# Reordered start, first output-projection tile and attention opening in an encoder block with a mixture of experts

**Profiler page.** One profiled execution on the slowest core, in us unless ns is written; L12 is line 12 of the kernel. 1 busy time (PEld: TensorE's weight loads), 2 busy tenths in 40 slices (PEclk: granted clock), 3 DMA queues, 4 the chain that ended last, 5 costly groups with the idle time before them and its releaser, 6 DMA issues.

```text
span 1182.9 us, 15278 instructions
## 1 busy us (share of the span) xinstructions
PE 1099.4 (93%) x5116; PEld 880.9 (74%) x5116; DVE 848.3 (72%) x1086; ACT 572.4 (48%) x730; POOL 319.2 (27%) x323
## 2 busy tenths in 40 slices
PE   5999999999997788899999899998999999999896
PEld 4988888887664556676688788887788888787784
DVE  4438999996346567666557645676999999797794
ACT  4531112122346554345423222225888888787883
POOL 3010000002083541000000000012457767665652
PEclk9999999999999998999999999998999999999998
DMA  6021123332100001000493235565999999898972
GB/s 242 1 55 38 50 89 97 98 106 90 45 35 19 1 1 36 1 1 1 121 324 88 59 117 212 204 208 185 322 355 322 315 317 308 299 320 283 325 244 34
DMA packets 115458, 176.46 MB, mean 149 GB/s; under 512 B 12331, under 2 KB 62678, under 8 KB 115414
## 3 DMA queue, kind: packets, MB, share of 16 engines
q1 hardware_dynamic: 102614, 150.69, 38.4%
q0 software_dynamic: 10432, 16.81, 6.0%
q10 hardware_dynamic: 2368, 8.41, 1.8%
HBM read 161.18 MB, written 35.65 MB: 166 GB/s over the span
## 4 chain that ended last, share of the span: by engine, by line
PE 46%; DVE 6%; DMA 6%; ACT 2%; issue 1%; ACTq 0%; DVEq 0%; POOL 0%; POOLq 0%; SPq 0%
PE pb L1573 11%; PE pb L1575 11%; PE pb L1574 11%; DMA wed_raw<-in_w_e_down 6%; PE pb L1739 4%; PE pb L1880 2%; PE pb L1803 1%; PE pb L1671 1%; PE pb L1727 1%; PE pb L1728 1%; PE pb L1726 1%; DVE prob_sums L1306 1%; ACT wgu_hi L986 1%; PE pb L1794 1%; PE pb L1866 1%
## 5 line engine op out<-in xcount | busy, mean ns | idle before, releaser
L1498 DVE TENSOR_TENSOR wgu_lo<-wgu_raw,wgu_hi 128x2048 fp32r<-128x2048 f32 x72 | 165.0, 2293 | 36.6 <-ACT wgu_hi L986 36.5
L1124 DVE SCALAR_TENSOR_TENSOR cv<-up,dwc,cv 128x1024 f32<-128x1024 f32 x120 | 154.1, 1284 | 3.7
L1573 PE MATMUL pb<-hT_hi,ws_hi 128*128 128x512 f32 x384 | 155.3, 404 | 1.3 <-ACT lnr L867 1.3
L986 ACT ACTIVATE wgu_hi<-wgu_raw 128x2048 fp32r (+1 forms) x72 | 137.8, 1916 | 31.2 <-DMA out<-x 13.5
L1575 PE MATMUL pb<-hT_hi,ws_lo 128*128 128x512 f32 x384 | 149.8, 390 | 0.0
L1574 PE MATMUL pb<-hT_lo,ws_hi 128*128 128x512 f32 x384 | 149.7, 390 | 0.0
L1573 PE MATMUL pb<-wgu_hi,hgT_hi 128*128 128x512 f32 x288 | 116.9, 406 | 1.9 <-DVE hgT_lo L1502 1.9
L1575 PE MATMUL pb<-wgu_hi,hgT_lo 128*128 128x512 f32 x288 | 113.0, 392 | 0.0
L1574 PE MATMUL pb<-wgu_lo,hgT_hi 128*128 128x512 f32 x288 | 112.4, 390 | 0.0
L726 POOL DMA_INDIRECT out<-yb,rcol x36 | 72.0, 2000 | 109.4 <-ACT yb L1047 55.4
L618 POOL TENSOR_SCALAR rs<-ss 128x1 f32<-128x1 f32 x16 | 4.2, 264 | 324.4 <-ACT h2T L946 297.5
(11 more groups left out here) (318 smaller groups left out, 2537.0 us busy)
## 6 DMA issues: line engine op xcount, KB each, us to landing
wgu_raw<-in_w_e_gate SPq DMA_DIRECT2D x32, 1024.0 KB, 8.1
wgu_raw<-in_w_e_up SPq DMA_DIRECT2D x32, 1024.0 KB, 18.4
wed_raw<-in_w_e_down SPq DMA_DIRECT2D x32, 1024.0 KB, 20.1
ws_raw<-in_w_in SPq DMA_DIRECT2D x24, 512.0 KB, 3.9
gates_kept<-gring ACTq DMA_DIRECT2D x16, 512.0 KB, 2.6
gates<-gates_kept SPq DMA_DIRECT2D x16, 512.0 KB, 7.2
xs<-in_x SPq DMA_DIRECT2D x8, 512.0 KB, 8.7
wout<-in_w_out SPq DMA_DIRECT2D x1, 4096.0 KB, 12.9
```

Source lines behind the costliest of these rows:

```text
L986: a.activation(wgu_hi[q % 2][:, :, ks, :], raw, ACT.Copy).then_inc(gu_hi, 1)
L1124: i = v.scalar_tensor_tensor(out=cv[:, c, :], in0=src, scalar=w, in1=cv[:, c, :], op0=ALU.mult, op1=ALU.add)
L1498: v.tensor_tensor(wgu_lo[q % 2][:, :, ks, :], wgu_raw[:, bass.ds((e + (SLOTS - 1)) % SLOTS, 1), :, ks, :].rearrange("p o g k f -> p (o g) ...
L1573: t_.matmul(out, w(0), m(0), start=start, stop=False)
```

**Timings so far.**

| what | value |
|---|---|
| time, median of 3 runs | 1184.67 us (1183.99 to 1185.15) |
| profiled execution, its span | 1182.9 us |
| PE busy | 1099.4 us (93%) |
| DVE / ACT / POOL busy | 848.3 / 572.4 / 319.2 us |
| first product with `wdn` | at 21.12 us |
| first key transposes of the attention | at 367.44 us |
| first product with W_out | at 667.55 us |

**Computes.**

```
h = rms(x, g_mix)
q_down, kv_down, k_rope, conv_in, gate_logits = split(h @ w_in)
q, k, v from rms(q_down) @ w_uq and rms(kv_down) @ w_ukv     # 8 heads
attn = softmax(q k^T / sqrt(96), masked by chunks of 64) v    # q, k RMS-normed and rotated
y_a = attn @ w_o_mla
y_b = silu(layer_norm(depthwise_conv(glu(conv_in)))) @ w_conv_out
merged = sigmoid(gA) * y_a + sigmoid(gB) * y_b
x = x + merged @ w_out
x = x + MoE(rms(x, g_ffn))   # 4 groups x 8 experts, top group, then top 2 experts
```

**Change tried.** Three joints are written in another order; no result is computed differently.

**Start.** The gain g_mix gets a semaphore of its own (`gain_in`) and PE transposes it before anything else (into bank 7); DVE copies only these eight columns ahead of the products with the gain. The products of tiles 0 and 1 and the low half of tile 0 stand ahead of the split of `wdn` on DVE, the high half of tile 0 ahead of the copies of `wdn` on ACT; POOL does its slices of `wdn` behind tile 1's root, not tile 2's. PE transposes tiles 0 and 1, runs eight fillers, and then transposes tile j + 1 (not j + 2) ahead of the products of tile j, nothing ahead of tile 0. The other small vectors are transposed behind tile 0's products and copied behind the product of tile 2.

**First tile of W_out.** ACT makes the high halves of W_out's slices 2 and 3 ahead of the last slice of `merged`, DVE the low half of slice 2 ahead of it. For tile 0, PE first runs five slices for both halves of the columns, then the last three for each.

**Opening.** The evaluation of the last gate moves on ACT from the end of the units into the list, ahead of `q0` of tile 4; PE waits at the list's start only for the gate before, and for the last one at its end. In the list `mT` of head 0 and the first two maxima of head 1 stand ahead of `q1`. At the end of the W_out stage, 11 of 28 fillers become three of 512 columns.

The diff, cut:

```diff
         OPENING = (keys(0) + [("qT", 0), ("ks", 3)] + keys(1) + [("qT", 1)] + keys(2) + [("qT", 2)] + keys(3) + [("qdT", GT)] + pieces(0)
-                   + [("q0", GT), ("q1", GT)] + pieces(1)[0:2] + [("mT", 0)] + pieces(1)[2:4] + [("kv0", GT), ("kv1", GT)])
+                   + [("q0", GT), ("mT", 0)] + pieces(1)[0:2] + [("q1", GT)] + pieces(1)[2:4] + [("kv0", GT), ("kv1", GT)])
...
                 rstd(rs1[:, j:j + 1], ss1[:, j:j + 1], D, mhalf[:, 0, 0:1]).then_inc(s_rs, 1)
-                if j == 2:
+                if j == 1:
                     pool.wait_ge(dn_hi, 2)
                     g.tensor_tensor(wdn[1][:, LO_SPLIT:KD, :], wdn_raw[:, LO_SPLIT:KD, :], wdn[0][:, LO_SPLIT:KD, :].bitcast(F32), ALU.subtract).then_inc(dn_lo2, 1)
...
-            for row, src, n in SMALL_VECS[:4]:
+            act.dma_start(vecs[V_GM:V_GM + KD, :], g_mix[0].rearrange("(a p) -> a p", p=P)).then_inc(gain_in, 16)
+            for row, src, n in SMALL_VECS[1:4]:
                 act.dma_start(vecs[row:row + n, :], src[0].rearrange("(a p) -> a p", p=P)).then_inc(small_in, 16)
...
+            def half_one(j):
+                act.wait_ge(s_hp, j + 1)
+                a.activation(hT[0][:, :, j * P:(j + 1) * P], hp[:, j % 2, :, :], ACT.Copy).then_inc(s_hi, 1)
+
             sumsq(0)
             sumsq(1)
+            half_one(0)
             act.wait_ge(wdn_in, 16)
             for ks in (slice(0, LO_SPLIT), slice(LO_SPLIT, KD)):
                 a.activation(wdn[0][:, ks, :], wdn_raw[:, ks, :], ACT.Copy).then_inc(dn_hi, 1)
+            half_one(1)
             sumsq(2)
             for j in range(NTILE):
-                act.wait_ge(s_hp, j + 1)
-                a.activation(hT[0][:, :, j * P:(j + 1) * P], hp[:, j % 2, :, :], ACT.Copy).then_inc(s_hi, 1)
+                if j >= 2:
+                    half_one(j)
...
+            def gate_out_of(u):
+                c = u - GLU_UNITS
+                if c == 0:
+                    act.wait_ge(u_ev, GLU_UNITS)
+                if c >= 2:
+                    act.wait_ge(gate_out[c % 2], 16 * (c // 2))
+                a.activation(gring[:, c % 2, :], banks(2 * (u % 2) + 2, 2), ACT.Sigmoid, bias=vcol[:, V_BG + c:V_BG + c + 1]).then_inc(u_ev, 1)
+                act.wait_ge(u_ev, u + 1)
+                act.dma_start(gates_d[c], gring[:, c % 2, :]).then_inc(gate_out[c % 2], 16)
...
+                elif u < IN_UNITS - 1:
+                    gate_out_of(u)
...
+                if (kind, t) == ("q0", GT):
+                    gate_out_of(IN_UNITS - 1)
...
+                if c == OUT_UNITS - 1:
+                    wout_half(2)
+                    wout_half(3)
...
-            row_scale(0)
-            row_scale(1)
-            dve.wait_ge(consts, 1)
-            dve.wait_ge(small_in, 16 * 13)
-            link(v.tensor_copy(posf[:, :], posi[:, :]))
-            v.tensor_copy(posf[:, :], posf[:, :]).then_inc(vec_c, 1)
-            dve.wait_ge(dn_hi, 1)
-            v.tensor_tensor(wdn[1][:, 0:LO_SPLIT, :], wdn_raw[:, 0:LO_SPLIT, :], wdn[0][:, 0:LO_SPLIT, :].bitcast(F32), ALU.subtract).then_inc(dn_lo, 1)
-            dve.wait_ge(vec_t, 1)
-            v.tensor_copy(vcol[:, 0:NV], pb[:, 6, 0:NV])
-            v.tensor_copy(dwc[:, :], pb[:, 6, 64:64 + TAPS * NC])
-            link(v.tensor_copy(posc[:, :], pb[:, 6, 256:256 + NTILE]))
-
-            v.memset(vcol[NOPE:P, V_NQ:V_NQ + 2], 1.0)
-            v.tensor_scalar(vcol[0:NOPE, V_NQ:V_NQ + 1], vcol[0:NOPE, V_NQ:V_NQ + 1], QK ** -0.5, None, ALU.mult)
-
...
-            for j in range(NTILE):
+            def vectors_out():
+                dve.wait_ge(vec_t, 2)
...
+            row_scale(0)
+            row_scale(1)
+            dve.wait_ge(vec_t, 1)
+            link(v.tensor_copy(vcol[:, V_GM:V_GM + KD], pb[:, 7, 0:KD]))
+            product(0)
+            product(1)
+            lo_half(0)
+            dve.wait_ge(consts, 2)
+            dve.wait_ge(small_in, 16 * 12)
+            link(v.tensor_copy(posf[:, :], posi[:, :]))
+            v.tensor_copy(posf[:, :], posf[:, :]).then_inc(vec_c, 1)
+            dve.wait_ge(dn_hi, 1)
+            v.tensor_tensor(wdn[1][:, 0:LO_SPLIT, :], wdn_raw[:, 0:LO_SPLIT, :], wdn[0][:, 0:LO_SPLIT, :].bitcast(F32), ALU.subtract).then_inc(dn_lo, 1)
+            lo_half(1)
+            row_scale(2)
+            row_scale(3)
+            for j in range(2, NTILE):
+                product(j)
+                if j == 2:
+                    vectors_out()
                 if j + 2 < NTILE:
                     row_scale(j + 2)
                 lo_half(j)
...
+                if c == OUT_UNITS - 1:
+                    wout_rest(2, 7)
...
+            pe.wait_ge(consts, 1)
+            pe.wait_ge(gain_in, 16)
+            t_.transpose(pb[:, 7, 0:KD], vecs[V_GM:V_GM + KD, :], ident[0:KD, 0:KD]).then_inc(vec_t, 1)
             scaled_T(0)
-            pe.wait_ge(consts, 1)
-            pe.wait_ge(small_in, 16 * 13)
-            pe.wait_ge(vec_c, 1)
-
-            t_.transpose(pb[:, 6, 0:NV], vecs[0:NV, :], ident[0:NV, 0:NV])
-            t_.transpose(pb[:, 6, 64:64 + TAPS * NC], dwr[:, :], ident[0:TAPS * NC, 0:TAPS * NC])
-            t_.transpose(pb[:, 6, 256:256 + NTILE], posf[:, :], ident[0:NTILE, 0:NTILE]).then_inc(vec_t, 1)
             scaled_T(1)
+            keep_busy(8, 5)
             for j in range(NTILE):
-                if j + 2 < NTILE:
-                    scaled_T(j + 2)
+                if 1 <= j and j + 1 < NTILE:
+                    scaled_T(j + 1)
                 if j == 0:
                     pe.wait_ge(dn_lo, 1)
                 pe.wait_ge(s_lo, j + 1)
@@ -1607,6 +1642,8 @@
                         pe.wait_ge(dn_lo2, 1)
                     i = three(pb[:, 6 + j % 2, 0:DOWN], lambda s: hT[s][:, k, j * P:(j + 1) * P], lambda s: wdn[s][:, k, :], k == 0, k == KD - 1)
                 i.then_inc(dn_ps, 1)
+                if j == 0:
+                    vectors_T()
...
             pe.wait_ge(ln_y, 1)
-            pe.wait_ge(u_ev, IN_UNITS)
+            pe.wait_ge(u_ev, IN_UNITS - 1)
             for kind, t in OPENING:
                 misc(kind, t)
+            pe.wait_ge(u_ev, IN_UNITS)
...
+            pe.wait_ge(wo_lo_ok, 6)
+            pe.wait_ge(mg_lo_ok, OUT_UNITS - 1)
+            for f in range(2):
+                for n, k in enumerate(WOUT_ORDER[:5]):
+                    x1_part(0, f, n, k)
+            pe.wait_ge(wo_lo_ok, 7)
+            pe.wait_ge(mg_lo_ok, OUT_UNITS)
+            for f in range(2):
+                for n, k in enumerate(WOUT_ORDER[5:], 5):
+                    if n == KD - 1:
+                        pe.wait_ge(wo_lo_ok, OUT_UNITS)
+                    i = x1_part(0, f, n, k)
+                i.then_inc(x1_ps, 1)
...
-            keep_busy(28)
+            keep_busy(17)
+            for half in (0, 1, 0):
+                rows = slice(64 * half, 64 * half + 64)
+                t_.matmul(pb[rows, 1, :], ident[:, rows], gffb[:, 0:512], start=True, stop=True)
```

More of the change, by code:

```diff
@@ L1358, in _ @@
                     wout_rest(1, 6)
-            wout_rest(2, 7)
             wout_rest(3, 8)
@@ L1841, in _ @@
                             h2_T(j, 0)
[L1842 removed]
+                        i = x1_part(j, f, n, k)
                     i.then_inc(x1_ps, 1)
```

69 lines of the change are left out of this document (34 added, 35 removed).

**After the run.** Change in run time: -1.3%.

The changed kernel takes 1168.57 us (median of four runs, 1168.06 to 1169.69) against 1184.33 us of the kernel before, measured beside it: ratio 0.9868, with a 95% interval of 0.9844 to 0.9892. The forecast was 1171.0, range 1165 to 1177.5. The profiled execution has a span of 1166.5 us, 16.4 less than before.

A forecast was written before the change was run, and what follows sets the result against it. TensorE was taken as the bound, with 46% of the chain, time lying where it idles or runs at half clock. Terms 2.8 + 5.9 + 5.0 = 13.7 us off the 1182.9 span, plus 1.8, gave 1171.0 us, range 1165 to 1177.5.

The forecast's parts named there:

- joint 1: Start, first loads and tile splits: PE starts tile 0 at 16.1 instead of 21.12; gain 2.8 us, upper end 4.4.
- joint 3: Opening of the attention: gate moved, maxima transposed earlier, first exponential at 386.45 instead of 391.52; 5.0 us, 2.1 to 5.5.
- The ten half-rate products: Start: ten of tile 0's 24 products taken at half rate, 0.34 us each, so the tile takes 6.1 us.
- POOL's share of wdn: Start: POOL's earlier split costs nothing while wdn's last three slices are asked for 3 to 5 us into tile 0.
- Rival C: Start gives nothing: DVE reaches wdn's low half after POOL has begun; -1.0 us, time 1174.7, chance 0.08.
- Joint 2: W_out's first tile: 30 products first, no wait; 5.9 us, 3.9 the stand and 2.0 half rate; lower end 4.9.
- the margins: W_out's first tile: DVE's splits ready 0.6 and 0.8 us before PE asks for them.
- the next late: Attention: POOL's roots for queries and keys done at 391.4, asked for by DVE at 392.3; just fits.
- Rival D: Attention takes back the opening's gain: 2.1 or nothing left of 5.0 us, time 1174 to 1176; chance 0.16.
- Rival B: Luckier clock: fewer half-rate stretches in the attention or after routing, 3 to 6 us more, 1165 to 1168; chance 0.13.
- The fillers: End of W_out: fillers re-cut into fewer, wider ones; put at 0, between -5 and +1 us.
- Rival E: Start: one tile of transpose lead too short, six tiles wait; 21 us lost, time 1192; chance 0.03.

The follow-up runs named there:

- again: The changed kernel executed once more with nothing edited, for another profile; median 1171.43 us.
- undo_wout: The changed kernel with the new order in W_out's first tile put back as before; 1171.79 us.
- shift_10: The changed kernel with ten more filler products, 2.3 us of pure delay, between the last projection tile and the first unit; 1167.95 us.
- undo_start: The changed kernel with the start put back as before (loads, tile splits, two tiles of lead); 1170.73 us.
- undo_gate: The changed kernel with only the last gate's table, activation and store put back ahead of the opening's keys; 1171.35 us, one run.
- no_start_fill: The changed kernel without the eight filler products behind the first sixteen transposes; 1172.21 us, one run.
- shift_5: The changed kernel with five filler products, 1.2 us of delay, between the projections and the first unit; 1168.76 us, one run.
- fill_routing: The changed kernel with 19 filler products instead of 3 ahead of the weighted routing products; 1165.87 us.

**Why the prediction was right, point by point.**

**The sum.** 13.7 us was forecast and 13.1 came from the three joints in the first profile. But that they agree is partly luck: joint 1 holds a late load there, and joint 3 a half-rate stretch that seven of nine profiles don't have. In the second profile of the same kernel (again) the three joints give 3.1, 6.7 and 5.7, 15.5 us in all, and the rest takes 2.2 back.

**Joint 1, forecast 2.8.** Measured 2.2 in the first profile. Six other profiles have this start with eight fillers and no delay put in; five of them reach the first unit between 59.60 and 59.71, and undo_wout at 58.12. Against 62.50 with the old start in the changed kernel that is 2.8 to 2.9, and once 4.4, the upper end of the forecast. The first profile is the odd one: wdn landed late, ACT began it at 12.20 and had waited 0.36 us for it, and tile 0 started at 16.55 where the others start at 15.7. The ten half-rate products came as assumed, and not in undo_wout and shift_10, where all 24 went at full rate. The five of the kernel before, from which the ten were guessed, stand in 21 to 23 us, where the granted clock reads 1.00; what slowed them the trace doesn't show.

One step was wrong: that POOL's share of wdn costs nothing. At full rate PE asks for it in 2.9 us, and shift_10 shows the wait, 0.77 us, because POOL's operation took 5.12 us there instead of 2.82. DVE and POOL did contend. In both kernels wdn's low half on DVE starts first and keeps its 2.3 us, POOL's operation starts 1.1 us behind it, and DVE's low half of tile 1 1.1 to 1.2 us behind POOL's. In the changed kernel POOL went ahead of that low half, which took 3.88 us instead of 1.21; in shift_10 the low half went ahead of POOL. The twelve profiles with the new start divide six and six. The Trainium skill (SBUF — State Buffer, Who interferes with whom) says that the order of issue decides who blocks; the trace agrees with it for wdn's low half and, in the changed kernel, for POOL, but in shift_10 the low half that starts later was not held up, so the order of starts does not settle that second step. What does stays open. Rival C did not come: DVE began wdn's low half 1.2 us ahead of POOL.

**Joint 2, forecast 5.9.** Measured 5.69 in every profile that has it. All the margins held: no wait at the two places where DVE's splits were due.

**Joint 3, forecast 5.0, upper end 5.5.** At full clock it is 6.7, seven times in nine, beyond the upper end, and 5.2 in the first profile, where the queries went partly at half rate; that this lies near 5.0 is luck. The mechanism was right, both halves of it, but both were sized too small: the gate's move 2.6 for 2.1, the order of the maxima about 4.2 for 2.9. The layout behind the keys was too long. The forecast had 22.64 us from the last unit to the first exponential, and undo_start shows 20.99. The difference comes in from 0.6 us at the end of the queries' first half, 0.6 in the transposed maxima, two pieces and the second half, 0.2 in the last pieces, and 0.6 in the keys and values, with 0.3 given back on ACT. Of the first 0.6, some 0.4 is there before the queries begin, since the gate's move brought them forward by 2.6 us and not 2.1. Behind that, I had laid groups of products end to end by their durations. The duration of a group holds the draining of its last product, under which the next already runs: the first half lasts 1.46 us but the next group begins 1.29 behind its start, and the keys and values last 1.88 but the scores begin 1.32 behind theirs. The step of joint 1 on the sixteen transposes took account of this; here I forgot it. POOL, the next late, was done at 389.88 and asked at 391.51: it fitted.

**The attention behind the opening.** Rival D, that it takes the gain back, did not come by the order: 184.7 in the mean with the new one, 186.2 with the old. Rival B, the luckier clock, is what happened in the first profile, where attention and branches together gave 1.5 us and the experts 1.7. In the experts' stage PE was busy for 342.0 us instead of 345.2, at a mean granted clock of 1.00 instead of 0.99, and stood idle for 1.4 us longer. In the second execution of the same kernel they cost 2.2 (attention +2.9, experts -0.7), which the full-clock opening paid for, and its median was 1171.43. So the forecast of 1171.0 lies within what the changed kernel does from one measurement to the next. The experts' stage moves by 5 us between kernels (356.0 to 361.2), and not by the clock alone: PE's idle time in it runs from 12.0 us (undo_gate) to 17.3 (no_start_fill), most of it waits for DVE's low halves. What makes those late was not looked into.

**The fillers, forecast 0.** Right: 130.44 and 130.45 us for the stage. **Rival E**, too short a lead at the start, did not come: PE waits for no low half after tile 0.

**What stays open.** Why the old opening ends in the same pattern of clock in five of five profiles, and the new one in several, the old one's among them; and why the fillers hold the clock at neither place. Whether a filler under the idle times of the attention itself would settle the pattern was not tried.

**What to carry to other kernels.**

Judge a change of a fraction of a percent by the stages it touches, marked by instructions that both traces have, and not by the total: W_out's tile 0 gave 5.7 us in every profile, while its undoing moved the median by less than that. When a chain on PE is laid out from grouped rows, take the distance from start to start, not the durations, and price a stretch at half rate as a term of its own that can come or stay away. Taking PE's idle time out by order gave more than its length where products ran at half rate behind it (3.8 us at W_out's tile 0 gave 5.7, 2.4 us ahead of the opening's last pieces about 4.2), and less where the next wait followed soon (3.2 us ahead of the keys gave 2.6); filling it with dummy work gave about 1 us at either place.

**What the runs showed of the hardware that I had not expected.**

The same instructions of the attention took 181.6 to 189.1 us, in executions that differ in nothing that orders them. PE's granted clock fell to 0.50, 1.2 GHz, in patterns that differ from one to the next but also come back: once only, 68 us behind the first exponential, in undo_start, shift_5 and shift_10, and at the places of the old opening in fill_routing. A pure delay of 2.3 us made the kernel no slower. The Trainium skill (TensorE: Matmul & The Clock Gate, Part 1: The HAM clock gate) says that what the clock is decided by runs freely and is not reset when a kernel starts. The new opening's scatter agrees with that; the old opening, 186.2 five times at five different times of arrival, doesn't show it. The length of an idle time does not decide alone either. PE waits 2.32 us ahead of the second branch unit in both kernels; the product behind it took 0.50 us in the kernel before, and in the changed one it started at half rate, from PE's timelines:

```profile
587.18 0.50 PE L1573 MATMUL pb<-aT_hi,ws_hi 128*128 128x512 f32 x1 [2.32 <-DVE aT_lo L1300]
```

```profile
576.82 0.80 PE L1599 MATMUL pb<-aT_hi,ws_hi 128*128 128x512 f32 x1 [2.32 <-DVE aT_lo L1325]
```

That is where the branches lost their 1.4 us.
